# Scores of queries and subkeys in an expert mixer: one fp32 product against three products of split halves

**Profile.** How to read it: one execution, slowest core, us unless ns; L and a number is a source line. 1 busy time by engine, 2 the same in 40 slices (tenths; PEclk the granted TensorE clock), 3 DMA queues, 4 the chain that set the end, 5 groups by cost and what they waited for, 6 DMA issues and landing times.

```text
span 2014.5 us, 35532 instructions
## 1 busy us (share of the span) xinstructions
PE 1926.0 (96%) x14267; PEld 1758.4 (87%) x14267; DVE 1462.6 (73%) x2696; ACT 751.0 (37%) x953; POOL 738.8 (37%) x600
## 2 busy tenths in 40 slices
PE   9998987888999999999999999998899999999997
PEld 8998976767459999988888888888899999999997
DVE  6616664775247778878887997885698788888887
ACT  6334543443032133445444545543223332233323
POOL 8235737560023101322322241221488544333440
PEclk9999988999999999999999999999999999999999
DMA  6212210020231135677888797779999999999993
GB/s 204 64 45 76 66 40 2 9 92 12 71 142 59 68 132 193 237 275 276 330 326 295 274 366 268 287 282 341 356 367 362 386 364 362 360 365 368 358 336 124
DMA packets 179180, 450.11 MB, mean 223 GB/s; under 512 B 15729, under 2 KB 92273, under 8 KB 168817
## 3 DMA queue, kind: packets, MB, share of 16 engines
q1 hardware_dynamic: 125472, 240.77, 34.5%
q0 software_dynamic: 42496, 151.03, 20.3%
q10 hardware_dynamic: 11088, 56.63, 6.9%
HBM read 383.26 MB, written 65.07 MB: 223 GB/s over the span
## 4 chain that ended last, share of the span: by engine, by line
PE 77%; DVE 9%; POOL 4%; DMA 3%; ACT 3%; issue 3%; SPq 1%; ACTq 0%; DVEq 0%; POOLq 0%
PE bank L2028 27%; PE bank L1943 23%; PE bank L1897 5%; PE bank L1360 5%; PE bank L1849 3%; DMA v_raw<-in_pv 2%; PE bank L1952 2%; PE bank L1380 1%; DMA sca<-in_pu_rows,pick 1%; PE bank L1919 1%; DVE u_lo L2602 1%; DVE sca L2608 1%; DVE pre L2166 1%; SPq L595 1%; PE bank L1570 1%
## 5 line engine op out<-in xcount | busy, mean ns | idle before, releaser
L1943 PE MATMUL bank<-xhi,u_hi 128*128 128x448 f32 x1008 | 380.0, 377 | 5.2 <-ACT actb L1236 5.2
L1943 PE MATMUL bank<-xhi,u_lo 128*128 128x448 f32 x1008 | 369.8, 367 | 0.0
L1943 PE MATMUL bank<-xlo,u_hi 128*128 128x448 f32 x1008 | 368.7, 366 | 0.0
L842 POOL DMA_INDIRECT sca<-in_pu_rows,pick x128 | 173.1, 1352 | 527.9 <-DVE sdot L2608 414.1
L2028 PE MATMUL bank<-w_hi,v_hi 128*128 128x416 f32 x1024 | 358.3, 350 | 6.1 <-DVE w_lo L2861 5.4
L2028 PE MATMUL bank<-w_lo,v_hi 128*128 128x416 f32 x1024 | 357.8, 349 | 0.0
L2028 PE MATMUL bank<-w_hi,v_lo 128*128 128x416 f32 x1024 | 357.7, 349 | 0.0
L1289 ACT ACTIVATE v_hi<-v_raw 128x4096 fp32r<-128x4096 f32 x32 | 115.9, 3621 | 394.1 <-PE bank L2028 355.7
L2867 DVE TENSOR_TENSOR v_lo<-v_raw,v_hi 128x4096 fp32r<-128x4096 f32 x32 | 141.6, 4425 | 95.7 <-ACT v_hi L1289 95.7
L2602 DVE TENSOR_TENSOR u_lo<-u_raw,u_hi 128x2048 fp32r<-128x2048 f32 x64 | 146.5, 2290 | 86.8 <-ACT u_hi L1208 82.5
L1943 PEld LDWEIGHTS bank<-xhi,u_hi 128*128 128x128 f32 x1008 | 189.7, 188 | 19.6 <-issue 5.6
(11 more groups left out here) (698 smaller groups left out, 3728.7 us busy)
## 6 DMA issues: line engine op xcount, KB each, us to landing
u_raw<-in_pu SPq DMA_DIRECT2D x64, 1024.0 KB, 5.1
v_raw<-in_pv SPq DMA_DIRECT2D x128, 512.0 KB, 8.6
act_scratch<-actb ACTq DMA_DIRECT2D x64, 448.0 KB, 6.1
wts<-act_scratch SPq DMA_DIRECT2D x32, 896.0 KB, 6.9
gate_scratch<-gst ACTq DMA_DIRECT2D x13, 2048.0 KB, 9.0
gring<-gate_scratch SPq DMA_DIRECT2D x32, 832.0 KB, 13.4
wring<-in_w_q SPq DMA_DIRECT2D x4, 2048.0 KB, 8.9
wp_raw<-in_w_in SPq DMA_DIRECT2D x7, 1024.0 KB, 5.4
```

The costliest lines, as they stand in the source:

```text
L842: pool.indirect_dma_start(rows_u[s % RING], None, pu_rows[:, :], bass.IndirectOffsetOnAxis(pick[:, s:s + 1], 0)).then_inc(s_row[s % RING], 16)
L1943: ins = mm(bank[b][:, 0:DS], lhsT, rhs[:, 0:DS], **on)
```

**Old kernel.**

| | us |
|---|---|
| median of 3 executions | 2018.05 |
| lowest and highest | 2012.18 and 2018.89 |
| the profiled execution | 2016.21 |
| its span, first to last instruction | 2014.5 |

**Computes.**

```python
q = (xb @ w_q).astype(jnp.float32).reshape(PEER_BLOCK, PEER_HEADS, 2, PEER_QDIM // 2)
s = jnp.einsum('bhpd,hpkd->bhpk', q, sub_keys.astype(jnp.float32))
sv, si = lax.top_k(s, PEER_TOPK)
cand = (sv[:, :, 0, :, None] + sv[:, :, 1, None, :]).reshape(PEER_BLOCK, PEER_HEADS, PEER_TOPK * PEER_TOPK)
cv, ci = lax.top_k(cand, PEER_TOPK)
...
act = jax.nn.gelu(jnp.einsum('bhkd,bd->bhk', u_emb[idx], xb).astype(jnp.float32), approximate=False)
return jnp.einsum('bhk,bhkd->bd', (gate * act).astype(v_emb.dtype), v_emb[idx])
```

**Change tried.** The queries of a block are kept as two f32r halves, `q_hi` (ACT, the same two copies out of PSUM) and `q_lo` (DVE, two subtractions that read the same PSUM banks). The subkeys are split once: `sub_hi` by one ACT instruction of 128x2048 behind `query_high(3)`, `sub_lo` by one POOL instruction of the same size between the low halves of weight blocks 2 and 3, in place of `subT`. A score tile is now three f32r products of 128 columns with 128 output rows, for the fourth column tile too. The halves have room for two blocks; unused tiles fill what `qT` took, so that nothing else moves in memory. The semaphore `low_columns_ready` takes the place of `xfT_ready` and `qT_ready`: five counts for the columns' low halves, then one for each block's `q_lo`.

```diff
-        qT = sb("qT", [128, 16, NT], scope=early)
+        q_hi = sb("q_hi", [128, 2, NT], f32r, scope=early)
+        q_lo = sb("q_lo", [128, 2, NT], f32r, scope=early)
...
 # GpSimd, in the loop over the weight blocks
+                if j == 2:
+                    pool.wait_ge(s_high, HIGH["sub"])
+                    TT(sub_lo[:, :, :], subT[:, :, :], sub_hi[:, :, :].bitcast(f32), ALU.subtract).then_inc(s_low, 1)
...
 # ScalarE
             query_high(3)
+            act.wait_ge(s_sub, 32)
+            act.activation(sub_hi[:, :, :], subT[:, :, :], ACT.Copy).then_inc(s_high, 1)
...
-                act.activation(qT[:, j, 0:HN], bank[b][:, 0:HN], ACT.Copy)
-                act.activation(qT[:, j, HN:NT], bank[b + 1][:, 0:HN], ACT.Copy).then_inc(S("qT_ready"), 1)
+                act.activation(q_hi[:, j % 2, 0:HN], bank[b][:, 0:HN], ACT.Copy)
+                act.activation(q_hi[:, j % 2, HN:NT], bank[b + 1][:, 0:HN], ACT.Copy).then_inc(S("q_hi_ready"), 1)
...
 # TensorE
             def scores(j):
-                pe.wait_ge(S("qT_ready"), j + 1)
+                pe.wait_ge(S("low_columns_ready"), 5 + j + 1)
                 if j == 0:
-                    pe.wait_ge(s_sub, 32)
+                    pe.wait_ge(s_low, LOW["sub"])
...
                 for t, (t0, n) in enumerate(FTILES):
-                    ins = mm(bank[4 + 2 * (j % 2) + t // 4][0:n, 128 * (t % 4):128 * (t % 4) + 128], qT[:, j, t0:t0 + n],
-                             subT[:, j, :], start=True, stop=True)
+                    out = bank[4 + 2 * (j % 2) + t // 4][:, 128 * (t % 4):128 * (t % 4) + 128]
+                    hi, lo = [half[:, j % 2, t0:t0 + 128] for half in (q_hi, q_lo)]
+                    for m, (q, k) in enumerate(((hi, sub_hi), (hi, sub_lo), (lo, sub_hi))):
+                        ins = mm(out, q, k[:, j, :], start=m == 0, stop=m == 2)
...
 # TensorE, the loop over query blocks, ahead of query(j)
-                pe.wait_ge(S("qT_ready"), j - 1)
+                pe.wait_ge(S("low_columns_ready"), 5 + j - 1)
...
 # TensorE, the first group of dots, tile e of two
                     if m == 0:
-                        pe.wait_ge(S("qT_ready"), 15 + e)
+                        pe.wait_ge(S("low_columns_ready"), 5 + 15 + e)
...
 # VectorE
+            def query_low(j):
+
+                dve.wait_ge(S("q_hi_ready"), j + 1)
+                b, at = 2 * (j % 2), j % 2
+                TT(q_lo[:, at, 0:HN], bank[b][:, 0:HN], q_hi[:, at, 0:HN].bitcast(f32), ALU.subtract)
+                TT(q_lo[:, at, HN:NT], bank[b + 1][:, 0:HN], q_hi[:, at, HN:NT].bitcast(f32), ALU.subtract
+                   ).then_inc(S("low_columns_ready"), 1)
+
+            query_low(0)
             for j in range(16):
+                if j < 15:
+                    query_low(j + 1)
                 dve.wait_ge(S("scores_done"), j + 1)
                 key_lists(j, (0, 1))
```

More of the change, by code:

```diff
@@ L299, in hybrid_step @@
         sub_sc.close()
+        sub_over = ExitStack()
+        sub_lo = sb("sub_lo", [128, 16, 128], f32r, scope=sub_over)
+        sub_over.close()
         actb = sb("actb", [128, 2, GU, DS], scope=first)
@@ L302, in hybrid_step @@
         early = ExitStack()
-        qT = sb("qT", [128, 16, NT], scope=early)
+        q_hi = sb("q_hi", [128, 2, NT], f32r, scope=early)
+        q_lo = sb("q_lo", [128, 2, NT], f32r, scope=early)
+        sb("q_pad0", [128, 768], scope=early)
+        sub_hi = sb("sub_hi", [128, 16, 128], f32r, scope=early)
+        sb("q_pad1", [128, 4096], scope=early)
         xq_a = sb("xq_a", [128, 4, NT], f32r, scope=early)
@@ L434, in hybrid_step @@
         order += ["wif", "w1", "rms", "w2"] + [f"w{i}" for i in range(3, 8)] + [f"n{i}" for i in range(14)]
-        order += ["q0", "t0", "q1", "t1", "t2", "t3", "t4"] + [f"q{j}" for j in range(2, 16)]
+        order += ["q0", "t0", "q1", "t1", "t2", "t3", "t4", "q2", "q3", "sub"] + [f"q{j}" for j in range(4, 16)]
         HIGH = {name: i + 1 for i, name in enumerate(order)}
@@ L440, in hybrid_step @@
         order += ["wif"] + [f"sq{kt}" for kt in range(1, KD)] + ["w1", "rms"] + [f"w{i}" for i in range(2, 8)] + [f"n{i}" for i in range(14)]
-        order += [f"q{j}" for j in range(16)]
+        order += ["q0", "q1", "q2", "sub"] + [f"q{j}" for j in range(3, 16)]
         LOW = {name: i + 1 for i, name in enumerate(order)}
@@ L1874, in turn_back @@
                 if t >= 2:
-                    pe.wait_ge(S("xfT_ready"), t - 1)
+                    pe.wait_ge(S("low_columns_ready"), t - 1)
                 for kt in range(KD):
@@ L1900, in _ @@
             pe.wait_ge(S("x1_ready"), 10)
-            pe.wait_ge(S("xfT_ready"), 3)
+            pe.wait_ge(S("low_columns_ready"), 3)
             for j in range(2):
@@ L1907, in _ @@
                     turn_back(4)
-            pe.wait_ge(S("xfT_ready"), 5)
+            pe.wait_ge(S("low_columns_ready"), 5)
             for j in range(2):
@@ L2549, in columns_low @@
                              hi[:, :, t0:t0 + n].bitcast(f32), ALU.subtract)
-                ins.then_inc(S("xfT_ready"), 1)
+                ins.then_inc(S("low_columns_ready"), 1)
             add_rows(0)
```

**Forecast.** The prediction took PE to bound the kernel. Products 3.2, start 0.5, wait at the stage's end 6.0 and clock 2.4 sum to 12.1 us, giving 2028.3 us from 2016.21; range 2019 to 2034, forecast's own 2025 to 2034.

**Outcome.** Change in run time: +0.65%.

| us | before | after |
|---|---|---|
| median of 9 executions each | 2012.18 | 2027.48 |
| lowest and highest | 2006.35 and 2021.57 | 2020.70 and 2033.86 |
| the profiled execution | 2016.21 | 2027.48 |
| its span | 2014.5 | 2025.8 |
| stage: first query product to first dots on the loop's line | 136.0 | 148.7 |

The time after is **1.0065 times the time before, [1.0042, 1.0088]**, about 13 us slower (8 to 18). The forecast was 2028.3, or 1.0060 times the profiled execution's 2016.21. It is 12.6 us longer after the change. The spans of the two traces differ by 11.3 us, since the part ahead of the stage is 1.0 us shorter and the part behind it 0.3 us shorter.

A forecast was written before the change was run, and what follows sets the result against it.

The forecast's parts named there:

- What bounds the kernel: Query and score stage: PE's instructions and waits set its length, and what it loses is kept to the end.
- The products: Scores of each block: 15 f32r products at 0.11 us against 1.45 us, +3.2 us; bounds 0.078 and 0.132 us a product.
- The start: First scores of the stage: PE waits about 0.5 us for POOL's sub_lo; bounds 0 and 2 us.
- The steady blocks: Blocks inside the stage: DVE's two subtractions, 0.8 us together, fit into its idle time and cost nothing.
- The end of the stage: First dots for tile 1: PE waits 6.0 us for block 15's q_lo, late on DVE; bounds 5.5 to 6.5.
- The clock: Behind PE's wait at the first dots: granted clock falls to 0.50, costing 2.4 us; bounds 0 and 2.6.
- Dense products: Scores: f32r products come as densely as 16-bit ones, 0.078 us each, -4.5 us; time 2020.6 us; chance 0.12.
- two records: Scores: each f32r product needs two records like fp32, 3.3 us a block, +29.6 us; time 2054.7 us; chance 0.06.
- The swallowed stall: Behind the stage: later PE waits shrink and absorb the 6.0 us wait and 2.4 us clock; about 2020 us; chance 0.10.
- the sign named for it: Behind the dots: PE's two later waits of 5.2 and 5.4 us would be shorter if the stall were swallowed.

The follow-up runs named there:

- experiment 4: The changed kernel with score products over 64 moving columns instead of 128, the weights unchanged; 2020.5 us in one execution.
- experiment 8: The changed kernel with the fourth score tile 64 rows wide, as it was before the change; 2021.22 us in one execution.
- experiment 3: The kernel before, still fp32, with the fourth score tile 128 rows wide like the others; ratio to before 0.9962 [0.9945, 0.9978].
- Experiment 1: The changed kernel with block 15's q_lo computed inside block 13's lists, right behind the first group's u_lo; ratio to before 1.0021 [1.0002, 1.0039].
- experiment 7: The changed kernel with block 15's q_lo behind block 13's lists but ahead of the second group's u_lo; 2028.21 us in one execution.
- experiment 5: The kernel before, with no edit, run again for a second trace; 2012.7 us in one execution.
- experiment 6: The changed kernel, with no edit, run again for a second trace; 2033.76 us in one execution.
- experiment 2: The kernel before with one added wait: first dots for expert tile 1 wait for the second group's u_lo; ratio to before 1.0031 [1.0012, 1.0050].

**Why the prediction came out, and which steps did not.**

**What bounds the kernel.** Right, as far as the runs can tell: the stage lost 12.6 us, and the time about 13 (8 to 18). The second traces show how little one trace says of the rest: behind the stage a kernel differs from itself by 3 to 5 us.

**The products.** 3.2 us forecast, 3.7 measured: 0.229 us a block where the step said 0.20. The mechanism, one load of 128 columns at 0.11 us a product, held, and experiments 4 and 8 confirm it. The prices of 0.132 and 0.078 us at the two bounds are out. The page "TensorE: Matmul & The Clock Gate" of the Trainium skill, section "LDWEIGHTS (loading the stationary operand)", puts a load at its columns divided by 1.2, in ns; an estimate worked out from that page is 107 ns for 128 columns and 53 for 64. The runs agree within 10 ns, with 0.111 and 0.058 to 0.063 us.

What the step had wrong is its other side. "A block's 1.45 us is 0.145 us a record" spreads over ten records what lies at one place. Records of one shape take 0.111 (experiment 3), and the rest, 0.35 us a block, is the 64-row tile's. The change pays five more records (+0.58 us a block between experiment 3's 7.443 and 8.018) and sheds that gap (-0.35). The difference of the two was forecast well from a figure that hid both, and with it an edit worth 0.4% was overlooked. The earlier trace rows gave the hint: 64-row records had a mean of 298 ns, above the 287 of the larger ones.

**The start.** 0.5 us forecast, 0.3 measured. The 128x2048 instruction on POOL took 4.63 us, as 2 x 2.38 predicts within 0.13; PE idled 0.2 us. The mechanism was right, its size a little too high.

**The steady blocks.** Right: nothing was lost there. The timeline of DVE after shows the cover used up to the last tenth, since `q_lo` ends as the scores do (709.24 on the chain) and the lists start at 709.27:

```profile
708.39 0.46 DVE L2795 TENSOR_TENSOR q_lo<-bank,q_hi 128x288 fp32r<-128x288 f32 x1 [1.13 <-ACT q_hi L1226]
708.77 0.45 DVE L2796 TENSOR_TENSOR q_lo<-bank,q_hi 128x288 fp32r<-128x288 f32 x1
709.27 0.50 DVE L2598 MAX8 sv<-bank 128x8 f32<-128x128 f32 x2
```

**The end of the stage.** 6.0 us forecast, 5.8 measured, behind eight products and released by `q_lo`, as the step said. Experiment 1 takes it away, experiment 7 halves it by the length of one `u_lo`.

**The clock.** 2.4 us forecast, 2.7 measured, and 0.50 as expected. One sentence of this step fell: "the pause of 2.61 us ahead of the stage shows nothing of the kind". In the second trace of the kernel before, the same pause did bring 3.4 us of slow clock. One trace without it was no proof.

**The rivals.** *Dense products* and *two records* are out: 0.111 us, and 80 single records for each of the three kinds of product in the groups after, of which one:

```profile
L1934 PE MATMUL bank<-sub_hi,q_hi 128*128 128x128 f32 x80 | 21.2, 265 | 0.2 <-POOL sub_lo L846 0.2
```

For the first of these two the prediction told the rule of about 81 ns a product (the same page, section "Back-to-back issue gap"); with f32r weights the measurement differs, 0.111, and it decides. *The swallowed stall* would have left some 4 us of cost; the ratio's interval begins at 0.42%, 8 us, and excludes it. That 2 or 3 us of the stall were taken up is not excluded (experiments 5 and 6). But the sign named for it, shorter waits of the earlier trace rows, was a bad one: the `actb` wait did shrink, from 5.2 to 2.0 us, and in the kernel before it is 2.0 us as well the second time.

**What to carry to other kernels.**

Before a small product is priced by "time of the block over its records", look at the starts one by one: one shape that differs can hold a quarter of the block's time, as here 0.34 of 1.45 us. Where a new step is put into an engine's loop, follow its last pass as well as its steady one, since there the work that was cover in the loop is not; and price a wait of PE together with the clock behind it. A wait far downstream that changes by 3 us in one pair of traces proves nothing until each kernel has been traced twice.

**What the hardware showed that was not expected.**

- fp32 products with 64 columns of weights between ones with 128: distances of 0.205, 0.160, 0.203 and 0.213 us, where all-128 has 0.109 to 0.112. f32r products in the same change of shape: 0.058 to 0.063 for the 64-column ones, no gap. Padding 64 columns to 128 saved 0.38% [0.22%, 0.55%] of the whole kernel.
- The clock behind a wait of PE: at 0.50 behind 5.4 us (experiment 2) and 5.8 (the change), behind 3.6 us (experiment 7), and behind 2.6 us in one (experiment 5) of the eleven traces that have this pause. It need not begin with the first product: in experiment 7 the four products of the first 0.7 us still had the full clock, and 0.50 came behind them.
